# A two-layer decoder trunk with top-2 experts on one core: token rows are scattered in two rounded parts, and both experts' rows are gathered together

## The edit

The gather forms both experts' rows with one matrix of 128 + 64 columns. For the pairs after the first it runs in four parts near the end of the pair before, into banks 0, 2, 7 and 6 of PSUM, and ScalarE keeps the light rows aside (`xl_next`) until the light expert is free for them. The matrix that scatters holds only 0 and 1, in float32r; the outputs are split into a rounded part and the rest, and both parts are multiplied and summed in PSUM. The gate is applied by VectorE, in the instruction that adds to h, so the heavy and the light outputs are added apart: eight additions for a pair in place of four. The four transposes of the two matrices form one group. The scatters are placed at other units of the pair, and after the last pair ScalarE copies the light outputs before it splits the first unit of ple_w_gate, and VectorE makes that unit's rest after its additions.

```diff
-        light_selgT = vf(NT * P)
+        def vfr(n):
+            at = vf.at
+            return vf(n), arena_b_r[:, at:at + n]
+        heavy_y, heavy_y_lo = vfr(D)
+        heavy_y_hi, light_y_hi = vfr(D)[1], vfr(512)[1]
+        selg = vf(2 * NT * P).rearrange("p (t s) -> p t s", t=2 * NT)
+        spread_r = vfr(2 * NT * P)[1]
+        spread_of = [spread_r[:, k * NT * P:(k + 1) * NT * P].rearrange("p (t s) -> p t s", t=NT) for k in range(2)]
+        vm = View(small, 0, 2 * MH * QD + MH * (NOPE + VD))
+        ROWS = P + LIGHT
+        sel = vm(NT * ROWS).rearrange("p (t s) -> p t s", t=NT)
+        xl_next = vm(KT * LIGHT)
         vx = View(xT_b, 0, 2 * NT * D)
         xl_f = vx(KT * LIGHT)
         xl = xl_f.rearrange("p (k s) -> p k s", k=KT)
-        light_s, light_h, light_y = vx(512), vx(512), vx(512)
+        light_s, light_h = vx(512), vx(512)
+        light_y_lo = xT_r[:, vx.at:vx.at + 512]
+        vx(512)
         elT_f = vx(FKT * LIGHT)
...
         def sc_done(i, n):
-            return i * 4 + n + 1
-        def xg_done(i, half):
-            return i * 2 + half + 1
+            return i * 8 + n + 1
+        def xg_done(i, part):
+            return part // 2 + 1 if isinstance(i, int) and i == 0 else i * 4 + part - 1
+        XG_BANKS = (0, 2, 7, 6)
+        def rows_of(b):
+            return psum[:, b, 0:2 * ROWS].rearrange("p (k s) -> p k s", k=2)
...
-            def gather(i, k, kt):
+            def first_rows(k, kt):
                 n = LIGHT if k else P
                 per_bank = 512 // n
-                o = psum[:, light_bank(i) if k else heavy_banks(i)[kt // 4], kt % per_bank * n:kt % per_bank * n + n]
-                if kt == 0:
-                    pe.wait_ge(sel_ready, step_done(i, k))
-                for t in range(NT):
-                    last = mm(o, xs[:, t, kt * P:kt * P + P], sel[:, t, 0:n], start=t == 0, stop=t == NT - 1)
+                o = psum[:, 5 if k else (1, 3)[kt // 4], kt % per_bank * n:kt % per_bank * n + n]
+                for t in range(NT):
+                    last = mm(o, xs[:, t, kt * P:kt * P + P], sel[:, t, k * P:k * P + n], start=t == 0, stop=t == NT - 1)
                 if kt % per_bank == per_bank - 1:
                     last.then_inc(lxg_full if k else xg_full, 1)
-            def scatter(k, n, b, first, final):
+            def gather(i, part):
+                o = rows_of(XG_BANKS[part])
+                for q in range(2):
+                    kt = 2 * part + q
+                    for t in range(NT):
+                        last = mm(o[:, q, :], xs[:, t, kt * P:kt * P + P], sel[:, t, :], start=t == 0, stop=t == NT - 1)
+                last.then_inc(xg_full, 1)
+            def scatter_heavy(n, b):
                 t, half = divmod(n, 2)
-                if k:
+                cols = slice(half * 512, half * 512 + 512)
+                mm(psum[:, b, :], spread_of[0][:, t, :], heavy_y_hi[:, cols], start=True, stop=False)
+                mm(psum[:, b, :], spread_of[0][:, t, :], heavy_y_lo[:, cols], start=False, stop=True).then_inc(sc_full, 1)
+            def scatter_light(t, y, bs, final):
+                for half in range(2):
                     rows = slice(half * LIGHT, half * LIGHT + LIGHT)
-                    last = mm(psum[:, b, :], selgT[k][rows, t, :], light_y[rows, :], start=first, stop=final)
-                else:
-                    last = mm(psum[:, b, :], selgT[k][:, t, :], heavy_y[:, half * 512:half * 512 + 512],
-                              start=first, stop=final)
-                if final:
-                    last.then_inc(sc_full, 1)
-            def scatter_both(i, n):
-                if n:
-                    pe.wait_ge(sc_free, sc_done(i, n - 1))
-                else:
-                    pe.wait_ge(selgT_ready, step_done(i, 1))
-                    pe.wait_ge(ly_ready, i + 1)
-                scatter(1, n, 6, True, False)
-                scatter(0, n, 6, False, True)
-            def spread_gates(i, k, b=7):
-                pe.wait_ge(selg_ready, step_done(i, k))
-                if k:
-                    pe.wait_ge(selgT_ready, step_done(i, 0))
-                elif b == 7:
-                    pe.wait_ge(hT_free, hT_done(i + 1, 1))
+                    last = mm(psum[:, bs[half], :], spread_of[1][rows, t, :], y[rows, :], start=not final, stop=final)
+                    if final:
+                        last.then_inc(sc_full, 1)
+            def spread(i, b=7):
+                pe.wait_ge(selg_ready, i + 1)
+                if b == 7:
+                    pe.wait_ge(lT_ready, ch_done(i, NCH - 1))
...
                     pe.wait_ge(lu_free, ch_done(i, NCH - 1))
-                for t in range(NT):
+                for t in range(2 * NT):
                     last = tr(psum[:, b, t * P:t * P + P], selg[:, t, :], ident)
                 last.then_inc(selgT_full, 1)
...
-                if u == 0 and ch == 0 and r in (0, 2):
-                    pe.wait_ge(xg_free, xg_done(i, r // 2))
+                if u == 0 and ch == 0 and (r in (0, 2) or not is_start(i, c)):
+                    pe.wait_ge(xg_free, xg_done(i, r))
...
                 later = not (isinstance(i, int) and i == 0)
-                if r == 0 and later:
-                    pe.wait_ge(lT_ready, i * NCH)
-                elif r == 2 and later:
-                    pe.wait_ge(selgT_ready, step_done(i - 1, 1))
+                if r in (0, 2, 4) and later:
+                    pe.wait_ge(sc_free, sc_done(i - 1, {0: 0, 2: 3, 4: 5}[r]))
...
@@ -1162,10 +1148,10 @@
                             heavy_in(i, s)
                         else:
                             heavy_down(i, s - DOWN0)
-                        if s in (9, 10, 17, 18, 25, 26, 29):
+                        if s == 5 and behind:
+                            spread(i - 1)
+                        elif s in (9, 10, 17, 18, 25, 26, 29):
                             heavy_hidden(i, (9, 10, 17, 18, 25, 26, 29).index(s))
-                        elif s in (12, 14) and behind:
-                            spread_gates(i - 1, (s - 12) // 2)
                         continue
                     of, c = light_at(i, s)
                     if c < DOWN0:
@@ -1173,43 +1159,84 @@
                     else:
                         light_down(of, c - DOWN0)
                     if s == 1:
+                        pe.wait_ge(xg_free, xg_done(i, 2))
                         light_hidden(of, NCH - 1, 7)
-                    elif s in (9, 11) and behind:
-                        gather_half(i, 1, (s - 9) // 2)
-                    elif s in (15, 17, 19, 21) and behind:
-                        scatter_both(i - 1, (s - 15) // 2)
-                    elif s in (23, 31, 39):
-                        light_hidden(of, (s - 23) // 8)
-                    elif s in (35, 37) and not last:
-                        gather_half(i + 1, 0, (s - 35) // 2)
+                    elif s == 7 and behind:
+                        pe.wait_ge(selgT_ready, i)
+                        pe.wait_ge(yl_ready, i)
+                        scatter_heavy(0, 7)
+                    elif s == 11 and behind:
+                        pe.wait_ge(hT_free, hT_done(i, 1))
+                        scatter_heavy(1, 7)
+                    elif s in (13, 15) and behind:
+                        pe.wait_ge(sc_free, sc_done(i - 1, (s - 11) // 2))
+                        scatter_heavy((s - 9) // 2, 7)
+                    elif s == 21 and behind:
+                        pe.wait_ge(lyl_ready, i)
+                        pe.wait_ge(hT_free, hT_done(i, 3))
+                        scatter_light(0, light_y_hi, (6, 7), False)
+                        scatter_light(0, light_y_lo, (6, 7), True)
+                    elif s == 33 and behind:
+                        pe.wait_ge(lT_ready, ch_done(i, 1))
+                        pe.wait_ge(hT_free, hT_done(i, 6))
+                        scatter_light(1, light_y_hi, (6, 7), False)
+                        scatter_light(1, light_y_lo, (6, 7), True)
+                    elif s == 23:
+                        if behind:
+                            pe.wait_ge(sc_free, sc_done(i - 1, 4))
+                        light_hidden(of, 0)
+                    elif s == 31:
+                        pe.wait_ge(lT_ready, ch_done(of, 0))
+                        light_hidden(of, 1)
+                    elif s == 39:
+                        pe.wait_ge(lT_ready, ch_done(of, 1))
+                        if last:
+                            pe.wait_ge(sc_free, sc_done(i - 1, 6))
+                        else:
+                            pe.wait_ge(xg_free, xg_done(i + 1, 3))
+                        light_hidden(of, 2)
+                    elif s == 35 and not last:
+                        pe.wait_ge(sel_ready, i + 3)
+                        pe.wait_ge(u_free, ch_done(i, NCH - 1))
+                        gather(i + 1, 0)
+                        gather(i + 1, 1)
+                    elif s == 37 and not last:
```

(193 more changed lines are left out.)

48 lines of the change are left out of this document (14 added, 34 removed).

## The computation

```python
for i in range(DEPTH):
    u = rms_norm(h, attn_norm_g[i]) @ w_in[i]
    ...                                   # convolution, SSD and attention groups
    h = h + jnp.concatenate([y_conv, y_ssd, y_mla], axis=-1) @ w_out[i]
    hn = rms_norm(h, ffn_norm_g[i])
    if i % 2 == 0:
        h = h + swiglu(hn, dense_w_gate[j], dense_w_up[j], dense_w_down[j])
    else:
        h = h + moe_top2(hn, moe_router[j], moe_w_gate[j], moe_w_up[j], moe_w_down[j])
    gate = jax.nn.sigmoid(rms_norm(h, ple_norm_g[i]) @ ple_w_gate[i])
    h = h + (p[i] @ ple_w_proj[i]) * gate
return rms_norm(h, final_norm_g)

def moe_top2(h, router, wg, wu, wd):
    ...
    logits = hf @ router
    top_val, top_idx = lax.top_k(logits, 2)
    gates = jax.nn.softmax(top_val, axis=-1)
    ...                                   # each expert's tokens are brought together in blocks
    yb = silu(x @ wg[e]) * (x @ wu[e]) @ wd[e]
    ys = yb * slot_gate[:, None]
    y = jnp.zeros(...).at[slot_tok].add(ys)
```

## Baseline

| what | before |
|---|---|
| time, median of 3 runs | 1467.08 us (1466.17 to 1467.7) |
| the profiled execution's own time | 1466.97 us |
| its span | 1465.2 us |
| TensorE (PE) busy | 1402.1 us, 96% |
| VectorE (DVE) busy | 848.1 us, 58% |
| ScalarE (ACT) busy | 686.1 us, 47% |
| chain that ended last | PE 72%, DMA 14%, DVE 8%, ACT 4% |
| moved in the span | 443.85 MB, mean 303 GB/s |

### Its profile

The page is one execution under the profiler, slowest core; times in us unless marked ns, Lnnn a source line. Parts: engine busy times, 40 slices in busy tenths (PEclk is TensorE's granted clock), DMA queues, the critical chain, the costliest instruction groups (busy, mean ns, idle before and its releaser), DMA issues.

```text
span 1465.2 us, 17498 instructions
## 1 busy us (share of the span) xinstructions
PE 1402.1 (96%) x6743; PEld 979.3 (67%) x6743; DVE 848.1 (58%) x936; ACT 686.1 (47%) x745; POOL 6.9 (0%) x14
## 2 busy tenths in 40 slices
PE   6999999999899998999999999999999999999987
PEld 6878888888797786655655556655556655565525
DVE  6996544652589878554545555545555445555415
ACT  6566452542655657443434443434443434443315
POOL 0000000000000000000000000000000000000000
PEclk9999999999999999999999999999999999999998
DMA  9415555555542039999999999999999999999991
GB/s 333 153 58 177 194 178 196 176 197 195 169 144 87 8 129 411 392 404 416 407 416 391 390 380 416 407 415 401 389 379 416 407 414 398 383 388 416 410 411 66
DMA packets 129619, 443.85 MB, mean 303 GB/s; under 512 B 6961, under 2 KB 21329, under 8 KB 114945
## 3 DMA queue, kind: packets, MB, share of 16 engines
q1 hardware_dynamic: 128640, 439.29, 78.6%
q0 software_dynamic: 896, 3.44, 0.7%
HBM read 440.61 MB, written 2.10 MB: 302 GB/s over the span
## 4 chain that ended last, share of the span: by engine, by line
PE 72%; DMA 14%; DVE 8%; ACT 4%; issue 2%; SPq 0%; DVEq 0%; ACTq 0%
PE psum L580 17%; PE psum L582 16%; PE psum L581 16%; PE psum L1083 12%; DMA ring<-in_moe_w_gate 6%; DMA ring<-in_moe_w_down 4%; DVE ring_lo L1880 3%; ACT w_hi L1401 2%; DMA ring<-in_moe_w_up 2%; PE psum L625 2%; PE psum L1001 2%; PE psum L1010 1%; PE psum L1012 1%; DMA ring<-in_ple_w_gate 1%; PE psum L643 1%
## 5 line engine op out<-in xcount | busy, mean ns | idle before, releaser
L1880 DVE TENSOR_TENSOR ring_lo<-ring,w_hi 128x2048 fp32r<-128x2048 f32 x169 | 386.6, 2290 | 351.4 <-ACT w_hi L1401 350.9
L1401 ACT ACTIVATE w_hi<-ring 128x2048 fp32r<-128x2048 f32 x169 | 322.7, 1911 | 367.3 <-DMA ring<-in_moe_w_gate 123.3
L1083 PE MATMUL psum<-ring,xT 128*64 128x512 f32 (+1 forms) x1472 | 307.3, 561 | 0.4 <-DMA ring<-in_moe_w_down 0.4
L582 PE MATMUL psum<-w_hi,hidden_b 128*128 128x512 f32 x560 | 218.9, 391 | 0.0
L1874 DVE TENSOR_TENSOR ring_lo<-ring,w_hi 128x2048 fp32r<-128x2048 f32 (+1 forms) x70 | 157.2, 2266 | 103.6 <-ACT w_hi L1395 103.5
L1083 PEld LDWEIGHTS psum<-ring,xT 128*64 128x64 f32 x1472 | 98.1, 136 | 166.5 <-issue 156.5
L580 PE MATMUL psum<-w_hi,hidden_b 128*128 128x512 f32 x448 | 186.1, 415 | 17.2 <-DVE ring_lo L1880 12.1
L581 PE MATMUL psum<-ring_lo,hidden_b 128*128 128x512 f32 x448 | 175.1, 391 | 0.0
L580 PE MATMUL psum<-w_hi,xT_parts 128*128 128x512 f32 (+1 forms) x384 | 149.5, 389 | 2.2 <-DVE xT_parts L1885 1.3
L582 PE MATMUL psum<-w_hi,xT_parts 128*128 128x512 f32 (+1 forms) x384 | 148.5, 387 | 0.0
L581 PE MATMUL psum<-ring_lo,xT_parts 128*128 128x512 f32 (+1 forms) x384 | 148.4, 386 | 0.0
(11 more groups left out here) (315 smaller groups left out, 1325.1 us busy)
## 6 DMA issues: line engine op xcount, KB each, us to landing
ring<-in_moe_w_gate SPq DMA_DIRECT2D x112, 1024.0 KB, 9.4
ring<-in_moe_w_up SPq DMA_DIRECT2D x112, 1024.0 KB, 9.2
ring<-in_moe_w_down SPq DMA_DIRECT2D x112, 1024.0 KB, 10.1
ring<-in_w_in SPq DMA_DIRECT2D x16, 1024.0 KB, 5.7
ring<-in_dense_w_gate SPq DMA_DIRECT2D x14, 1024.0 KB, 5.1
ring<-in_dense_w_up SPq DMA_DIRECT2D x14, 1024.0 KB, 5.1
ring<-in_dense_w_down SPq DMA_DIRECT2D x14, 1024.0 KB, 5.0
ring<-in_w_out SPq DMA_DIRECT2D x8, 1024.0 KB, 4.9
```

Source lines behind the costliest of these rows:

```text
L582: return mm(o, a[1], b[0], start=False, stop=final)
L1083: last = mm(psum[half * LIGHT:half * LIGHT + LIGHT, b, 0:n], x, w[:, half * n:half * n + n], start=first, stop=final)
L1401: A(heavy_high(c), raw(g), ACT.Copy).then_inc(hi_ready, 1)
L1880: V.tensor_tensor(low(g), raw(g), f32(heavy_high(c)), ALU.subtract).then_inc(lo_ready, 1)
```

## Timing with the edit

Change in run time: -1.1%.

| | before | after |
|---|---|---|
| median | 1467.37 us (4 runs) | 1451.78 us (1451.07 to 1452.02, 4 runs) |
| ratio | | 0.9894, 95% interval 0.9877 to 0.9912 |
| span of the profiled execution | 1465.2 us | 1449.9 us |
| PE, DVE, ACT busy | 1402.1, 848.1, 686.1 us | 1385.0, 864.9, 691.9 us |

The kernel became 15.6 us faster; the forecast was 14 us (1453 us, range 1445 to 1464). The sum was near, its terms were not.

What follows compares the result with a forecast made beforehand. The prediction took TensorE and the weight stream to bound the kernel together where the change acts. About 11 us coming back plus 3 us at the end made 14 us: 1453 us, range 1445 to 1464.

Steps and rivals of the forecast that it cites:

- TensorE and the stream bound the kernel together: Where the change acts: PE busy 155.31 of 160 us at 405 GB/s; among bunched extra products always busy, stream at 367 GB/s.
- 8.7 us of PE less for each pair: Gathers from 8.0 to 4.0 us, scatters from 8.4 to 3.7 us, for three pairs with a follower: 26 us in all.
- About 11 us come back: In three stretches of some 80 us the stream's deficit is at most 22 us; about 11 us return as time.
- 3 us at the end: After the last pair: early copy of the light result takes 2.6 us off; little of the last scatters' 3.2 us survives.
- The way to the other side: Extra copies and eight additions delay splits, waits on PSUM banks 6 and 7 stop PE: 1472 us; chance of slower 0.08.

## Looking back

### Why the prediction's sum was right and its terms were not

**The main cause, by the runs.** A pair of experts has one long stretch (44 of its 84 units of weights, 1 MB each, from a transpose of the light expert's hidden values to the next) into which the kernel before put its light gathers and all its scatters. PE was busy for 116.2 of its 119.3 us and the weights came at 390 GB/s. The change took 8.4 us of PE out of it (107.7 us), and the stretch fell to 110.8 us at 411 GB/s: from then on the landing of the weights sets its length. Before, PE had not been idle at all in the last 82.8 us of the stretch, while the stream fell to 380 GB/s. The other three stretches gave back 3.8 us, so a pair is 4.8 us shorter (219.9 to 215.2 us), and from the first transposes of a light expert's hidden values to the last ones the kernel is 15.0 us shorter (757.3 to 742.2 us). That the place matters and not only the sum was shown by a kernel with the change's places, copies and additions, but with its gathers taken apart, its scatters in float32 and two further light scatters that the result does not need. TensorE did 214.6 us of work in a pair, against 215.3 us before; it took 1458.1 us, 7.8 us less than the kernel before. Over the whole stage it had 735.6 us of PE against 736.5 us, and the stage was 9.0 us shorter. What the new additions and copies by themselves add or take in these 7.8 us was not told apart from the places. The rest of the gain, 7.3 us by the ratios, goes with work saved, most of it where the joined gathers stand: with the gathers taken apart again the time rose by 5.4 us. With the scatters in float32 again it rose by 2.2 us, within the intervals, and from the first to the last of those transposes that kernel's trace took no longer (741.8 us), so a gain from the rounded parts as such is not shown.

**That TensorE and the stream bound the kernel together** was right, and it was read rightly from a window in which PE was fully busy while the stream fell to 367 GB/s.

**"8.7 us of PE less for each pair" was too much.** The forecast had 4.0 us from the gathers and 4.7 us from the scatters. The pair's busy PE fell from 215.3 to 209.7 us, by 5.6 us. Two prices in this step were off. A gather product of 192 columns was taken at 0.25 us, the price at 64 columns, but a burst of eight took 2.87 us, 0.36 us each; joining a product of 128 and one of 64 columns saves 0.12 us (bursts of 3.79 and 2.87 us for eight such pairs), not 0.25. Two float32r parts were taken at 2 x 0.23 us, the distance of products in a long row; with scatters in float32 the first stretch held 1.6 us more of PE for its five positions, so a float32 product and its two parts differ by 0.3 us each and not by 0.6. And one saving was missed: the scatters of the two halves of the light outputs, 64 rows each, run side by side once they follow each other into two banks: two float32 products took 1.13 us, where one alone had taken 1.12 us.

**"About 11 us come back" was too little.** The forecast had PE save 26 us in three pairs, the stream's deficit be 22 us at most, and half of that come back. Over the stage PE saved 16.1 us (736.5 to 720.5 us), and the stage gave 15.2 us. The step treated the extra products as one sum over the pair, half of which the stream would hide. What is hidden depends on the place. In the stretch with the joined gathers PE was busy for its whole length, and 1.9 us more of gathers made the pair 1.9 us longer; in the long stretch 1.6 us more of scatters made it 0.1 us longer, on average over three pairs. And the stream is a floor: with 3.3 us less of PE in a pair, at the cost of part of the result, the pair took 215.3 us (the change's 215.2 us), and the time was 0.9896 of before (the change's 0.9894). So the change took nearly all that was to be had in this stage by cheaper products.

**"3 us at the end" did not arrive.** The light outputs are copied as soon as they exist, 2.6 us earlier, as forecast. The last scatters are 2.4 us shorter (1.4 against 3.8 us), of which 0.2 us survives, since VectorE makes the rest of the first unit of ple_w_gate only behind its additions; that too was forecast. So the first product with ple_w_gate starts 7.9 us behind the last product of the light expert in place of 10.7 us, 2.8 us earlier. But the granted clock of TensorE fell between 1410 and 1411 us from 1.00 to 0.50, its lower level of 1.2 GHz, after PE had been busy for 1.94 of 3 us (1405 to 1408 us) and 1.39 of 2 us (1408 to 1410 us), and stayed there to 1421 us. The first twelve of these products came 0.43 us apart in place of 0.23 us: 2.4 us lost. The kernel before had its low clock as well, after a wait of 3.4 us, but it fell on the float32 scatters (PEclk 0.50 from 1426 to 1430 us) and was over when the products with ple_w_gate began. With the gaps filled by products that nobody reads, the clock stayed at 1.00 and the end took 39.9 us and not 42.6 us; the kernel's time was 1.0 us lower by ratio, within the intervals. The Trainium skill says of it in "TensorE: Matmul & The Clock Gate", Part 1, that the default state is throttled and activity releases the throttle; these runs agree: the same twelve products ran at 0.43 us behind idle time and at 0.23 us behind filler.

**The way to the other side**, a loss of 5 us by delayed splits and by waits on PSUM banks 6 and 7, did not occur. VectorE has 3.9 us more work in a pair (115.8 to 119.8 us), ScalarE 1.9 us, and the waits of PE for the split's rest in the stage grew only from 15.2 to 19.9 us (600 to 1380 us before, 600 to 1365 us after). The second stretch takes 42.2 us, when its 16 units need 41 at the rate shown: by that rate 16.5 units landed in it, and 43.4 in the first stretch, which used 44. So it fills up what the first drew from the ring, an estimate from the windows' rates; together they take 153.0 us.

A saving put too high (26 against 16.1 us), a share that comes back put too low (11 of 26 against 15.2 of 16.1 us) and a gain at the end that did not arrive cancelled: 11 + 3 against 15.2 + 0.1 us. That the sum came within 1.6 us of the measured gain is luck.

### What to carry to other kernels

Where two limits are close, cut the loop into stretches and hold, for each, the engine's work against the landing of its data: products are free in a stretch that waits for data and cost their full time in one that doesn't, so moving them can be worth as much as making them cheaper. A ring of slots lets one stretch borrow from the next: add neighbours before the comparison. Ask at the end of a stage what the engine's clock will be when the next products start; removing a wait ahead of them is worth little if they then run at half clock. And a price read from one shape (2.00 us for eight products of 64 columns, 2.05 us with 128, but 2.87 us with 192) can be a floor and not a rate.

### What the runs showed of the hardware

- Two products that contract 64 rows each, on the lower and the upper half of the rows and into two PSUM banks, run side by side: four float32 records in 1.13 us against two records in 1.12 us for one alone. The Trainium skill describes this in "TensorE: Matmul & The Clock Gate", Part 3 (small matmuls on different rows of the array run concurrently); this case's trace agrees.
- Eight float32 products with a 128x128 stationary side took 2.00 us with 64 columns, 2.05 us with 128 and 2.87 us with 192; one with 512 columns, alone, 1.05 us.
- In the changed kernel the low clock was still granted from 1415 to 1421 us, when PE was busy for 5.8 of 6 us; it is over in the window from 1421 us.
- With less PE work in the long stretch, the weights came at 410 to 411 GB/s over 110 to 112 us, whether the stretch held 107.2 or 110.8 us of PE work; with 116.2 us they came at 390 GB/s.
